# Matmul operands at multiples of 256 bytes with weights 64 bytes past them, and the gate product ahead of the weights' low part

**Profile.** The page is one execution under the profiler, slowest core; times in us unless marked ns, Lnnn a source line. Parts: engine busy times, 40 slices in busy tenths (PEclk is TensorE's granted clock), DMA queues, the critical chain, the costliest instruction groups (busy, mean ns, idle before and its releaser), DMA issues.

```text
span 2961.2 us, 61219 instructions
## 1 busy us (share of the span) xinstructions
PE 2783.0 (94%) x26612; PEld 2633.2 (89%) x26612; DVE 2008.7 (68%) x2888; ACT 1226.4 (41%) x1634; POOL 340.5 (11%) x332
## 2 busy tenths in 40 slices
PE   7999998999999998988999989999999998989999
PEld 5888886999998777987999888999999998988998
DVE  5787776777776787677656865676565577647654
ACT  2323224445444334434544432555454444144643
POOL 5000001202011121003110020021020101000301
PEclk9999998999999998998998999999999999999999
DMA  8355353899996776998656622456576664233664
GB/s 291 115 188 162 107 172 101 243 257 283 256 267 190 209 232 190 264 285 220 185 166 163 158 73 87 115 157 185 166 200 173 176 165 107 87 103 119 178 168 132
DMA packets 747401, 525.17 MB, mean 177 GB/s; under 512 B 19370, under 2 KB 711788, under 8 KB 747004
## 3 DMA queue, kind: packets, MB, share of 16 engines
q1 hardware_dynamic: 741808, 515.87, 60.8%
q0 software_dynamic: 4128, 5.06, 0.6%
q10 hardware_dynamic: 1196, 0.32, 0.0%
HBM read 520.07 MB, written 2.94 MB: 177 GB/s over the span
## 4 chain that ended last, share of the span: by engine, by line
PE 40%; DVE 9%; ACT 6%; issue 5%; DMA 1%; POOL 0%; DVEq 0%; SPq 0%; ACTq 0%; POOLq 0%
PE bank L519 11%; PE bank L520 11%; PE bank L521 11%; ACT weights_hi L487 4%; DVE weights_lo L498 2%; DVE conv_out L2374 1%; PE bank L2548 1%; PE bank L2540 1%; PE bank L2552 1%; PE bank L1520 1%; PE bank L548 1%; DMA weights_raw<-in_ffn_w 1%; DVE side_sums_odd L620 0%; DVE side_sums L620 0%; DVE conv_out L2371 0%
## 5 line engine op out<-in xcount | busy, mean ns | idle before, releaser
L498 DVE TENSOR_TENSOR weights_lo<-weights_raw,weights_hi 128x2048 fp32r<-128x2048 f32 (+3 forms) x414 | 852.8, 2060 | 367.9 <-ACT weights_hi L487 367.6
L487 ACT ACTIVATE weights_hi<-weights_raw 128x2048 fp32r<-128x2048 f32 (+3 forms) x414 | 709.7, 1715 | 596.9 <-PE bank L521 479.7
L519 PE MATMUL bank<-ffn_in_hi,weights_hi 128*128 128x256 f32 x1184 | 340.9, 288 | 28.1 <-DVE ffn_prod L1388 17.5
L520 PE MATMUL bank<-ffn_in_lo,weights_hi 128*128 128x256 f32 x1184 | 334.2, 282 | 0.0
L521 PE MATMUL bank<-ffn_in_hi,weights_lo 128*128 128x256 f32 x1184 | 333.9, 282 | 0.0
L519 PE MATMUL bank<-mix_in_hi,weights_hi 128*128 128x256 f32 x960 | 280.5, 292 | 11.0 <-DVE conv_in L2404 4.4
L519 PE MATMUL bank<-mac_in_hi,weights_hi 128*128 128x256 f32 x1024 | 288.5, 282 | 2.2 <-DVE mac_prod L2157 1.7
L520 PE MATMUL bank<-mac_in_lo,weights_hi 128*128 128x256 f32 x1024 | 287.6, 281 | 0.0
L521 PE MATMUL bank<-mac_in_hi,weights_lo 128*128 128x256 f32 x1024 | 287.6, 281 | 0.0
L520 PE MATMUL bank<-mix_in_lo,weights_hi 128*128 128x256 f32 x960 | 272.7, 284 | 0.0
L521 PE MATMUL bank<-mix_in_hi,weights_lo 128*128 128x256 f32 x960 | 272.3, 284 | 0.0
(11 more groups left out here) (437 smaller groups left out, 7008.0 us busy)
## 6 DMA issues: line engine op xcount, KB each, us to landing
weights_raw<-in_ffn_w SPq DMA_DIRECT2D x132, 512.0 KB, 6.4
weights_raw<-in_w_in SPq DMA_DIRECT2D x120, 512.0 KB, 5.1
side_weights<-in_ada_w SPq DMA_DIRECT2D x86, 576.0 KB, 4.4
weights_raw<-in_ffn_wg SPq DMA_DIRECT2D x88, 512.0 KB, 4.0
weights_raw<-in_ffn_wu SPq DMA_DIRECT2D x88, 512.0 KB, 5.3
weights_raw<-in_ffn_wd SPq DMA_DIRECT2D x64, 704.0 KB, 4.6
weights_raw<-in_ffn_w SPq DMA_DIRECT2D x48, 704.0 KB, 7.2
side_weights<-in_ada_w SPq DMA_DIRECT2D x112, 256.0 KB, 3.2
```

The costliest lines, as they stand in the source:

```text
L487: k.s.activation(k.w_hi[i % HIGHS][:, 0:n], k.raw[s % RING][:, 0:n], ACT.Copy).then_inc(*k.hi.up())
L498: k.v.tensor_tensor(k.w_lo[s % RING][:, 0:n], k.raw[s % RING][:, 0:n], k.w_hi[i % HIGHS][:, 0:n].bitcast(F32), ALU.subtract).then_inc(*k.l ...
L519: k.te.matmul(out, l[0], r[0], start=first, stop=False)
L520: k.te.matmul(out, l[0], r[1], start=False, stop=False)
```

**Old kernel.**

| what | value |
| --- | --- |
| median of 3 runs | 2943.21 us (2938.38 to 2951.15) |
| profiled execution, its own time | 2962.52 us |
| span in the profile | 2961.2 us |
| mean granted TensorE clock | 0.967 of full |
| TensorE matmul busy | 2783.0 us (94%), 26612 matmuls |
| TensorE weight load busy | 2633.2 us (89%) |
| VectorE busy | 2008.7 us (68%) |
| ScalarE busy | 1226.4 us (41%) |
| GpSimd busy | 340.5 us (11%) |
| DMA | 525.17 MB, mean 177 GB/s |

**Reference program.**

```python
def swiglu(a, w13, w2):                      # first block, three times here
    gate, up = jnp.split(a @ w13, 2, axis=-1)
    return (jax.nn.silu(gate) * up) @ w2
...
    for l in range(DEPTH):                   # second block, DEPTH = 2
        mod = c_act @ ada_w[l] + ada_b[l]
        ...
        f = swiglu_2(modulate_2(rmsnorm(h, ln_ffn1[l]), sh1, sc1), ffn1_wg[l], ffn1_wu[l], ffn1_wd[l])
        h = h + MACARON_WEIGHT * gt1[:, None, :] * f
        u = modulate_2(rmsnorm(h, ln_mix[l]), sh2, sc2)
        m = hybrid_mixer(u, w_in[l], ...)
        h = h + gt2[:, None, :] * m
        f = swiglu_2(modulate_2(rmsnorm(h, ln_ffn2[l]), sh3, sc3), ffn2_wg[l], ffn2_wu[l], ffn2_wd[l])
        h = h + MACARON_WEIGHT * gt3[:, None, :] * f
    return rmsnorm(h, final_norm)
```

**Patch.** The offset modulo 256 bytes of the operands goes from 64 to 0 and that of the weights from 128 to 64. Three small tiles of 192 bytes in all move ahead of the weights. In the up products of both kinds of feed-forward part, VectorE does the gate product first, then the low part of the weights, then the low part of the gate product; in the first block the side steps follow after these. In the second block this order holds from the sixth slab on (`LATE` = 6).

```diff
-OPERAND = 64
-STATIONARY = 128
+OPERAND = 0
+STATIONARY = 64
...
         m = self.mem = Sbuf(nc)
+        self.ret_dec = m.take("ret_decay", [P, 2 * RET_H])
+        self.alog = m.take("a_log", [P, 2, DN_H])
+        self.cact = m.take("silu_c", [P, 3 * KD])
         m.at += (STATIONARY - m.at) % LINE
...
-        self.cact = m.take("silu_c", [P, 3 * KD])
...
-        self.ret_dec = m.take("ret_decay", [P, 2 * RET_H])
-        self.alog = m.take("a_log", [P, 2, DN_H])
...
 def dve_ffn_up(k, sides, other):
     v = k.v
     for i in range(KF):
-        dve_lo(k)
-        for _ in range(sides.up[i]):
-            dve_side(k)
         v.wait_ge(*k.gated.at(i + 1))
         v.wait_ge(*k.mid_lo.at(i - 1))
         v.tensor_tensor(k.prod[i % 2][:, :], k.gate[i % 2][:, :], k.GB[ffn_turn(k, i) % 2][0][:, T:2 * T],
                         ALU.mult).then_inc(*k.ev.up())
+        dve_lo(k)
         v.wait_ge(k.ev.h, ffn_turn(k, i) + 1)
         v.wait_ge(*k.mid_hi.at(i + 1))
         v.tensor_tensor(k.mid[1][:, i, :], k.prod[i % 2][:, :], k.mid[0][:, i, :].bitcast(F32),
                         ALU.subtract).then_inc(*k.mid_lo.up())
+        for _ in range(sides.up[i]):
+            dve_side(k)
...
     for i in range(KF):
-        dve_lo(k)
+        if i < LATE:
+            dve_lo(k)
...
         if i >= LATE:
             v.wait_ge(*k.gated.at(i + 1))
             v.tensor_tensor(x, g, bank[1][:, 0:T], ALU.mult).then_inc(*k.ev.up())
+            dve_lo(k)
             v.wait_ge(k.ev.h, turn + 1)
```

**Predicted.** It took a ScalarE-VectorE loop, not TensorE, to pace the first block's up products, and TensorE to be full in the second's. 2943 - 16 (22 less 6 given back) - 8 for addresses = 2919 us, range 2870 to 2950.

**Outcome.** The kernel now needs 1.3% less time.

The kernel after takes 2905.93 us (median of 4 runs, 2896.91 to 2908.60) against 2941.16 us for the kernel before in the same comparison (2938.38 to 2951.15). The ratio is 0.9866 with a 95% interval of 0.9841 to 0.9891 (the two medians alone give 0.9880, inside it), so it is 1.3% faster. The kernel after was timed once more on another occasion: 2912.67 against 2951.15 us, ratio 0.9891 (0.9858 to 0.9923).

A forecast was written before the change was run, and what follows sets the result against it.

The forecast's parts named there:

- this ring: First block's up products: high part, low part, side product and gate product wait on each other across ScalarE and VectorE.
- 6.12 us a slab: First block's up products: predicted distance between slabs before the change, set by ScalarE and VectorE rather than TensorE.
- ring term: First block's up products: low part and side product, 3.6 us, leave the ScalarE-VectorE loop; 22 us gained before 6 us returns.
- 17.5 us: First block's up products: TensorE's wait in 33 slabs for the bank the gate product empties, expected to go.
- 5 us for refilling the pipeline: First block's up products: some 5 us more gained because the matmul pipeline no longer refills after 33 stops.
- sum for VectorE: First block's up products: VectorE's remaining work, about 4.4 us a slab, is shorter than TensorE's 48 products.
- give-back of 6 us: First block: faster slabs wait for weights from nearly full DMA engines, down products start with fewer slabs ready; 16 us net.
- Addresses: Whole kernel: new operand and weight offsets have a small, uncertain effect on TensorE's reads, put at 8 us faster.
- The lean: Whole kernel: the new offsets' small effect was expected to fall on the fast side, 8 us.
- Second-block order: Second block's up products: TensorE is full, 40.00 of 40 us, so reordering VectorE's work is worth nothing.

**Why the prediction was right in direction and time, and too small in its main term.**

**The main cause.** VectorE's side step stood in a ring with ScalarE: the next high part of the weights began only after the gate product, and the gate product stood behind the low part and the side step. One turn took 6.25 us where TensorE needs 5.44 for its 48 matmuls. On TensorE's own timeline, from the first gate product of a stage to the first matmul of its down products, the three up stages of the first block went from 381.6 to 352.1 us, and in a second pair of traces from 383.6 to 356.1: 27.5 to 29.5 us less. With only the side steps moved behind the gate product they already took 356.7 us and the kernel 2911.3 us, ratio 0.9880 (0.9855 to 0.9905); the addresses alone left them at 383.3 us and the kernel at 0.9989 of its time. The prediction named this ring, and that was right. It took the low part out as well, which the runs show was not needed: with it the stages took 356.1 us. Its 6.12 us a slab holds for the first stage; the other two had 6.25.

**The ring term was too small: 22 us forecast for the up stages, 27.5 to 29.5 measured.** The prediction took the 17.5 us that TensorE's list of waits gave for the gate product and added 5 us for refilling the pipeline. That list counts only the time in which no matmul at all was under way. A stop costs more than that, as TensorE's timeline shows:

```profile
1209.62 0.28 PE L521 MATMUL bank<-ffn_in_hi,weights_lo 128*128 128x256 f32 x1
1210.33 0.36 PE L519 MATMUL bank<-ffn_in_hi,weights_hi 128*128 128x256 f32 x1 [0.42 <-DVE ffn_prod L1388]
1210.52 0.28 PE L520 MATMUL bank<-ffn_in_lo,weights_hi 128*128 128x256 f32 x1
1210.63 0.28 PE L521 MATMUL bank<-ffn_in_hi,weights_lo 128*128 128x256 f32 x1
```

Across the stop two matmuls start 0.70 us apart instead of 0.11, and the next one starts 0.19 us later instead of 0.12. The two excesses make 0.66 us, and the list has 0.42 of them. The missing 0.24 us are the same at nearly every stop, 8 us in 33, where the prediction had 5. The remaining 2 to 4 us are of the size of a second effect, the two start distances of matmuls described at the end; how much of them is the ring is not shown.

A stop comes only once TensorE has used up its lead. In the third stage of the kernel before there was none until 1210.33 us, 38 us after the first gate product: two banks let TensorE get ahead of VectorE, by 0.8 us a slab, and it was up to 5.9 us ahead when it began the down products. So the distance of two gate products, 6.25 against 5.44 us, overstates the gain: from first to last gate product the stages went from 395.2 to 353.7 us, 41.5 us less, 12 of which TensorE had never lost.

The prediction's sum for VectorE, 4.4 us a slab and so shorter than the 48 matmuls, holds for slabs with one side step. The last six of the third stage carry two; three of these came 7.77 us apart before, and in the kernel after two of the distances there are still 5.73 us, with VectorE idle for about 0.1 us in each.

**The give-back of 6 us is not in the traces.** The prediction feared that the DMA engines, at 0.97 of their time, would stretch the faster up stages, and that the down products would start with an emptier ring of slabs. From the second slab of an up stage to its last, TensorE in the first block never waited for the weights' low part in either trace of the kernel after; the third stage ran at 288 GB/s and a share of 1.00, most slabs at 5.44 us. The DMA share in the down products did rise to 1.06:

```profile
1145.00:1263.00 118.00, 118.00 (x1235) 117.58 (x1234) 94.89 (x93) 56.05 (x65) 0.00 (x0) 1.00 1.00 288
1263.00:1340.00 77.00, 65.78 (x767) 63.69 (x765) 60.08 (x75) 30.51 (x30) 17.32 (x11) 0.95 1.06 308
```

But the three stages of down products took no longer on TensorE, 191.9 and 192.6 us in the two traces after against 194.6 and 191.9 before. With their down products the three parts went from 576.2 to 544.0 us, and in the second pair from 575.5 to 548.7: 27 to 32 us net, where the prediction had 16. With the new order of the first block alone the parts took 548.5 us, and the kernel 2920.8 us against 2948.2, 27 us less.

**Addresses: 8 us forecast on the fast side, 3 us measured, between 9 us faster and 2 us slower.** With the addresses alone the ratio was 0.9989 (0.9971 to 1.0008). The lean has no support in the runs; the effect may be nothing.

**Second-block order: nothing forecast, 6 to 16 us measured.** With that order alone the kernel took 2935.6 us, ratio 0.9963 (0.9947 to 0.9980). TensorE hardly ever waits for the gate product there, 1.7 us in four waits over the whole kernel before, and no stage shortened at an equal slab period. This part of the gain is measured but its cause is open.

The parts agree with the whole: the ratios of the three changes alone, 0.9910, 0.9989 and 0.9963, multiply to 0.986, and the whole change has 0.9866. The forecast of 2919 us lay 13 us above the 2905.9 measured. It was that near partly by luck: the ring with its give-back was sized 11 us or more too small and the second-block order, at nothing, missed 6 to 16 us more, while the unsupported lean on the addresses made up for about 5. A single pair of traces would mislead here: the two first profiled executions differ by 56 us (2961.2 and 2905.2), and two executions of the kernel before by 14 us (2961.2 and 2947.3).

**What to carry to other kernels.**

Look for rings between two engines that prepare data for a third: write the starts of one turn below each other, add their distances, and compare with the time the third engine needs for the same slab; any work in the turn that nobody waits for goes behind the instruction that closes it. Price the cure on the third engine's own timeline, from the start of its stage to its first instruction of the next one. Its recorded idle time understated the gain (17.5 us against 27.5 to 29.5), and the difference of the periods on the producers' side overstated it (38 to 41.5), because the third engine had been working ahead. And before a few microseconds in one trace are explained, take a second trace of the unchanged kernel.

**What the hardware showed that was not expected.**

Matmuls of 128x256 fp32r that follow each other without a gap start either 113.3 or 117.8 ns apart (5.44 and 5.65 us for 48). The granted clock is 1.00 in both (342 and 356 matmuls in two stretches of 40 us of the kernel after). An unbroken run of matmuls mostly keeps its value: each trace has 50 to 57 such runs of 60 matmuls or more, and all but two to four of them stay at it to the end. A new run can have the other value. In the second up stage of the kernel after it went from 5.65 to 5.44 us a slab right at a longer slab of 6.37 us, in which TensorE also did 72 matmuls of one column (802.57 to 803.28 us). The identical program showed 0 of 4 second-block stages at the short period in one trace and 2 of 4 in another. A stage of up products is 3.0 us longer at the long period (117.20 against 114.23 us), and its 16 down slabs are 3.88 us apart against 3.74. From these an estimate is 5.2 us for each stage of the second block. The kernel after had three stages at the short period in its first trace and the kernel before none, so that some 16 of the 56 us between these two executions are such draws, and they can account for a good part of the distance between runs of one kernel.

What decides the value was not found; neither the offsets of the tiles nor the order of VectorE's work fixed it. That either shifts the odds is not excluded: the three traces at the new addresses have 9 of 12 second-block stages at the short period, the five at the old ones 7 of 20. By the same estimate that would be worth about 8 us, which the 9 us at most that the addresses alone may have gained leave room for.

The Trainium skill, TensorE: Matmul & The Clock Gate, section "Wait — 56ns, not 53.3ns?", gives start distances of N / 2.4 GHz plus about 2.5 ns for a warm array. By that the estimate for 256 columns is 109.2 ns; this case's traces have 113.3 and 117.8, so for these fp32r passes the measurement decides, and it has two values.
